# Expert rows: gate row applied inside the experts, combination and shift on VectorE alone, projection weights asked for behind the first rows

### What does this kernel compute?

```python
for i in range(DEPTH):                       # DEPTH = 2
    mod = cond @ ada_w[i] + ada_b[i]
    sh1, sc1, g1, sh2, sc2, g2 = jnp.split(mod, 6, axis=-1)
    h = modulate(rmsnorm(x, norm_g[i, 0]), sh1, sc1)     # h * (1 + sc1) + sh1
    y = conv_mixers(h, ...) if i % 2 == 0 else attn_mixers(h, ...)
    x = x + g1[:, None, :] * y
    h = modulate(rmsnorm(x, norm_g[i, 1]), sh2, sc2)
    x = x + g2[:, None, :] * hier_moe(h, ...)
return rmsnorm(x, final_norm_g)

# hier_moe: each token goes to 2 of 32 experts; rows are sorted into blocks of 128
def expert_block(args):
    xb, e = args
    return (jax.nn.silu(xb @ w_gate[e]) * (xb @ w_up[e])) @ w_down[e]
y_rows = y_rows * row_gate[:, None]          # then added up per token
```

### What does the change do?

VectorE's half of each expert product is multiplied by the gate row as it leaves PSUM, so behind the experts only columns 0 to 511 are still gated, on VectorE. GpSimd's gate products and shifts are gone: VectorE does the gating and the shift of all tiles, in a new order of calls. In the attention projection SyncE asks for the first slot of weights once the rows of tile 0 have landed, then for the shift row, then for the second slot; GpSimd starts the gathers of tile 1 when those of tile 0 have landed. ScalarE squares tile 0 ahead of splitting the first weights.

```diff
@@ expert phase, VectorE, down_rows
-                nc.vector.tensor_copy(y[:, par, BANK:D], down_bank(1)[:, :]).then_inc(y_by_dve, 1)
+                nc.vector.tensor_tensor(y[:, par, BANK:D], down_bank(1)[:, :], G["mod"][:, 5 * D + BANK:6 * D], ALU.mult).then_inc(y_by_dve, 1)
@@ Combine
-        if t not in self.on_pool:
-            dve.wait_ge(self.summed, t + 1)
-            self.nc.vector.tensor_tensor(u, u, self.gate_row, ALU.mult).then_inc(self.gated_by_dve, 1)
-
-    def gate_pool(self, pool, t):
-        u = self.rows[1][:, t, :]
-        pool.wait_ge(self.summed, t + 1)
-        self.nc.gpsimd.tensor_tensor(u, u, self.gate_row, ALU.mult).then_inc(self.gated_by_pool, 1)
+        dve.wait_ge(self.summed, t + 1)
+        self.nc.vector.tensor_tensor(u[:, 0:BANK], u[:, 0:BANK], self.gate_row, ALU.mult).then_inc(self.gated, 1)
@@ attention projection, SyncE
             mod_part(D, 2 * D).then_inc(mod_loaded[0], 16)
+            for k in range(TOP_E):
+                sp.wait_ge(combine.gathered[k][0], 16)
+            weights.load(sp, 1)
             mod_part(0, D).then_inc(mod_loaded[1], 16)
             weights.load(sp, Weights.RING)
@@ TensorE, turn_rows
-                if t == 0:
-                    pe.wait_ge(by_dve, 1)
-                else:
-                    pe.wait_ge(by_pool, t)
+                pe.wait_ge(shifted, t + 1)
@@ ScalarE
             combine.weigh(act, 0)
+            combine.square(act, 0)
             weights.split_high(act, 0, last_user)
-            combine.square(act, 0)
@@ GpSimd
-            combine.gather(pool, range(2))
+            combine.gather(pool, range(1))
+            for k in range(TOP_E):
+                pool.wait_ge(combine.gathered[k][0], 16)
+            combine.gather(pool, range(1, 2))
             pool.wait_ge(weights.loaded[0], weights.loads_done(0))
             combine.gather(pool, range(2, TT))
-            for t in range(1, TT):
-                shift_rows(t)
+            pool.wait_ge(shifted, TT)
@@ VectorE
             def scale_rows(t):
                 combine.scale(dve, t, rows[:, t, :], both[:, :]).then_inc(scaled, 1)
-                if t == 0:
-                    dve.wait_ge(scaled, 1)
-                    dve.wait_ge(mod_loaded[1], 16)
-                    V.tensor_tensor(rows[:, t, :], rows[:, t, :], shift, ALU.add).then_inc(by_dve, 1)
+                dve.wait_ge(scaled, t + 1)
+                dve.wait_ge(mod_loaded[1], 16)
+                V.tensor_tensor(rows[:, t, :], rows[:, t, :], shift, ALU.add).then_inc(shifted, 1)
...
             combine.add(dve, 0)
-            weights.split_low_dve(dve, 0)
             dve.wait_ge(gain_done, 1)
             scale_rows(0)
+            weights.split_low_dve(dve, 0)
             combine.sum(dve, 1)
+            combine.add(dve, 1)
             split.low_parts(dve, 0)
             weights.split_low_dve(dve, 1)
-            combine.add(dve, 1)
+            scale_rows(1)
             combine.sum(dve, 2)
-            scale_rows(1)
             combine.add(dve, 2)
+            split.low_parts(dve, 1)
             combine.sum(dve, 3)
-            split.low_parts(dve, 1)
             scale_rows(2)
@@ final phase
-        combine = Combine(nc, ph, G, gate_row, rows, [1, 3])
+        combine = Combine(nc, ph, G, gate_row, rows)
...
-            for t in (1, 3):
-                combine.gate_pool(pool, t)
...
             combine.sum(dve, 1)
+            combine.add(dve, 1)
             dve.wait_ge(loaded, 16)
             finish(0)
             combine.sum(dve, 2)
-            combine.add(dve, 1)
             combine.add(dve, 2)
             finish(1)
             combine.sum(dve, 3)
+            combine.add(dve, 3)
             finish(2)
-            combine.add(dve, 3)
             finish(3)
```

More of the change, by code:

```diff
@@ L2829, with __init__ @@
 class Combine:
-    def __init__(self, nc, ph, G, gate_row, rows, gate_on_pool, squares=None):
+    def __init__(self, nc, ph, G, gate_row, rows, squares=None):
         self.nc, self.G, self.gate_row, self.rows = nc, G, gate_row, rows
@@ L2836, in __init__ @@
         self.summed = ph.sem("rows_summed")
-        self.gated_by_pool = ph.sem("rows_gated_by_pool")
-        self.gated_by_dve = ph.sem("rows_gated_by_dve")
+        self.gated = ph.sem("rows_gated")
         self.added = ph.sem("rows_added")
@@ L2846, in __init__ @@
         self.inv_done = ph.sem("inv_done")
-        self.on_pool = gate_on_pool
     def gather(self, pool, tiles=range(TT)):
@@ L2863, in sum @@
         self.nc.vector.scalar_tensor_tensor(u, u, self.G["gate"][:, 1, t:t + 1], self.rows[0][:, t, :], ALU.mult, ALU.add).then_inc(self.summed, 1)
-        if t not in self.on_pool:
-            dve.wait_ge(self.summed, t + 1)
-            self.nc.vector.tensor_tensor(u, u, self.gate_row, ALU.mult).then_inc(self.gated_by_dve, 1)
-    def gate_pool(self, pool, t):
-        u = self.rows[1][:, t, :]
-        pool.wait_ge(self.summed, t + 1)
-        self.nc.gpsimd.tensor_tensor(u, u, self.gate_row, ALU.mult).then_inc(self.gated_by_pool, 1)
+        dve.wait_ge(self.summed, t + 1)
+        self.nc.vector.tensor_tensor(u[:, 0:BANK], u[:, 0:BANK], self.gate_row, ALU.mult).then_inc(self.gated, 1)
     def add(self, dve, t):
-        if t in self.on_pool:
-            dve.wait_ge(self.gated_by_pool, self.on_pool.index(t) + 1)
-        else:
-            dve.wait_ge(self.gated_by_dve, t + 1 - len([p for p in self.on_pool if p < t]))
+        dve.wait_ge(self.gated, t + 1)
         X = self.G["X"][:, t, :]
@@ L3184, in attn_project_phase @@
         scaled = ph.sem("scaled")
-        by_pool = ph.sem("shifted_by_pool")
-        by_dve = ph.sem("shifted_by_dve")
+        shifted = ph.sem("shifted")
         turned = ph.sem("turned")
-        combine = Combine(nc, ph, G, mod(5), room, [], squares)
+        combine = Combine(nc, ph, G, mod(5)[:, 0:BANK], room, squares)
         w_rows = ph.sb("w_index_rows", [IDX_HEADS, SEQ])
@@ L3976, in second_block @@
     moe(nc, 1, G, routers[1])
-    combine_final_phase(nc, G, mod(5))
+    combine_final_phase(nc, G, mod(5)[:, 0:BANK])
 def build(nc, d, parts, parts2):
```

### What did one profiled run look like?

How to read it: one execution, slowest core, us unless ns; L and a number is a source line. 1 busy time by engine, 2 the same in 40 slices (tenths; PEclk the granted TensorE clock), 3 DMA queues, 4 the chain that set the end, 5 groups by cost and what they waited for, 6 DMA issues and landing times. The chain is left out here.

```text
span 3263.8 us, 40653 instructions
## 1 busy us (share of the span) xinstructions
PE 2984.4 (91%) x14028; PEld 2409.3 (74%) x14028; DVE 2449.4 (75%) x2660; ACT 1419.0 (43%) x1704; POOL 416.4 (13%) x236
## 2 busy tenths in 40 slices
PE   7988999999989999779979999995988979999994
PEld 6766888877768788567767888883765767888883
DVE  4575898565667885667868999994677568999996
ACT  1242211022332110372327777773336227777774
POOL 0110122211101123100000000002323000000001
PEclk9998999999989999899969999997999969999997
DMA  4142764332425752263249999974312349999993
GB/s 167 65 162 75 244 212 146 112 128 78 162 65 195 230 171 103 91 168 91 74 144 382 384 369 377 388 297 151 103 51 88 106 164 386 380 378 384 390 384 134
DMA packets 346507, 667.25 MB, mean 204 GB/s; under 512 B 21937, under 2 KB 138605, under 8 KB 338173
## 3 DMA queue, kind: packets, MB, share of 16 engines
q1 hardware_dynamic: 339612, 642.58, 55.7%
q0 software_dynamic: 6752, 22.81, 2.0%
HBM read 612.20 MB, written 53.13 MB: 204 GB/s over the span
## 5 line engine op out<-in xcount | busy, mean ns | idle before, releaser
L2790 DVE TENSOR_TENSOR expert_w_low<-expert_w_raw,expert_w_high 128x2048 fp32r<-128x2048 f32 x290 | 663.4, 2289 | 65.9 <-ACT expert_w_high L2751 62.6
L2751 ACT CAST expert_w_high<-expert_w_raw 128x2048 fp32r<-128x2048 f32 x290 | 555.0, 1915 | 192.1 <-PE bank L144 180.8
L142 PE MATMUL bank<-expert_w_high,expert_x_high 128*128 128x512 f32 x928 | 379.5, 409 | 6.7 <-DVE expert_w_low L2790 4.5
L142 PE MATMUL bank<-first_XH,first_w_high 128*128 128x512 f32 (+1 forms) x944 | 369.4, 391 | 0.5 <-DVE first_w_low L222 0.5
L144 PE MATMUL bank<-expert_w_high,expert_x_low 128*128 128x512 f32 x928 | 365.2, 394 | 0.0
L143 PE MATMUL bank<-expert_w_low,expert_x_high 128*128 128x512 f32 x928 | 364.0, 392 | 0.0
L143 PE MATMUL bank<-first_XL,first_w_high 128*128 128x512 f32 (+1 forms) x944 | 363.0, 385 | 0.0
L144 PE MATMUL bank<-first_XH,first_w_low 128*128 128x512 f32 (+1 forms) x944 | 362.8, 384 | 0.0
L222 DVE TENSOR_TENSOR first_w_low<-first_w_raw,first_w_high 128x2048 fp32r<-128x2048 f32 (+2 forms) x94 | 287.1, 3054 | 3.2
L220 DVE CAST first_w_high<-first_w_raw 128x2048 fp32r<-128x2048 f32 (+2 forms) x94 | 111.6, 1188 | 171.4 <-PE bank L144 151.2
L2623 POOL DMA_INDIRECT expert_x_rows<-h_rows,slot_token x58 | 67.4, 1162 | 1258.3 <-PE bank L2656 854.0
(11 more groups left out here) (524 smaller groups left out, 5987.7 us busy)
## 6 DMA issues: line engine op xcount, KB each, us to landing
expert_w_raw<-in_moe_w_gate_dram SPq DMA_DIRECT2D x116, 1024.0 KB, 10.5
expert_w_raw<-in_moe_w_up_dram SPq DMA_DIRECT2D x116, 1024.0 KB, 13.1
expert_w_raw<-in_moe_w_down_dram SPq DMA_DIRECT2D x58, 1024.0 KB
modulation<-in_moe_w_down_dram SPq DMA_DIRECT2D x58, 1024.0 KB, 14.4
ffn_mod_w<-in_ada_w_dram SPq DMA_DIRECT2D x48, 1024.0 KB, 4.9
first_w_raw<-in_w_up_dram SPq DMA_DIRECT2D x88, 512.0 KB, 6.4
first_w_raw<-in_w_down_dram SPq DMA_DIRECT2D x22, 1024.0 KB, 4.8
first_w_raw<-in_w_in_dram SPq DMA_DIRECT2D x20, 1024.0 KB, 4.9
```

The costliest lines, as they stand in the source:

```text
L142: nc.tensor.matmul(out, rounded(st[0]), rounded(mv[0]), start=start, stop=False)
L2751: nc.scalar.copy(rounded(high[:, part_of(e, n), :]), weights.place(place)).then_inc(w_high, 1)
L2790: nc.vector.tensor_tensor(rounded(low[:, part_of(e, n), :]), weights.place(place), high[:, part_of(e, n), :], ALU.subtract).then_inc(w_spl ...
```

### What were the times without the change?

| | |
|---|---|
| median of three runs | 3265.83 us |
| profiled execution, its own time | 3265.62 us |
| its span in the profile | 3263.8 us |
| mean granted TensorE clock | 0.952 |
| TensorE busy | 2984.4 us (91%) |
| VectorE busy | 2449.4 us (75%) |
| ScalarE busy | 1419.0 us (43%) |
| GpSimd busy | 416.4 us (13%) |

### What did the forecast say?

The prediction took the two places where rows are combined to be what counts: 8 us less ahead of the attention projection and 5 us less in the last phase, 3265.8 - 13 = 3252.8, predicted as 3253 us, range 3248 to 3260.

### Did it help?

Change in run time: -0.29%.

| | before | changed |
|---|---|---|
| median | 3270.3 us (12 runs, 3265.82 to 3272.8) | 3261.02 us (12 runs, 3257.81 to 3263.9) |
| ratio | | 0.9971, 95% interval 0.9963 to 0.998 |
| profiled execution, its own time | 3265.62 us | 3261.5 us |
| its span | 3263.8 us | 3259.7 us |
| mean granted TensorE clock | 0.952 | 0.950 |

The change makes the kernel 0.29% faster (0.20% to 0.37%), 9.3 us by the medians, where 13 us were forecast. The kernel before was run nine more times and came out at 3269.5 to 3272.8 us, 2 to 7 us above the three runs that the prediction started from (3265.82 to 3267.26).

A forecast was written before the change was run, and what follows sets the result against it.

The forecast's parts named there:

- The product in the experts is free: Expert stage: multiplying a bank by an SBUF row takes 0.68 us like the copy, so the 58 blocks cost nothing more.
- the way to a slower kernel that the prediction named: Expert loop: the product delays each bank's release by 0.4 us in 58 blocks, +23 against -13, 3276 us; slower given 0.03.
- The final phase gives 5 us: Last phase, VectorE's chain: stretch by GpSimd's gating (about 2.1 and 0.3 us) goes, about 3 us of waits filled; -5 us.
- The first sum starts 2 us sooner: Ahead of the attention projection: first sum waited 3.6 us on gathers; with weights asked for behind them, 2 us sooner.
- From the first sum to the second turn 20 us instead of 25.9: Head of the attention projection: VectorE alone needs 20 us up to TensorE's second turn instead of 25.9, 6 saved.
- The savings that the prediction names: Head: gate products 0.65 instead of 1.23, a 1.2 addition moved ahead, shift 1.2 instead of 3.25, no third sum and gate.
- The weights then land at about 2233 and still come before VectorE wants them: Head: the 2 MB of weights, asked for behind the gathers, land at about 2233 us, before VectorE wants them.
- so what brings this turn forward moves all that follows: Head: values after TensorE's second turn ran almost gapless, so an earlier second turn moves everything behind it.
- the prediction's 8 us: Head of the attention projection: 6 us saved up to the second turn and 2 us at the first sum, together -8 us.
- Late weights would eat the 8 us: 3261.: Head: less extreme way to miss, late weights cancel the 8 us gained there, leaving 3261 us.
- The base: Time of the kernel before that the forecast subtracted from: 3265.8 us, from three runs of 3265.82 to 3267.26.

### Why was the prediction right in direction and too large in size?

The prediction said 3253 us, in a range of 3248 to 3260, 13 us less than before, of which 8 at the head of the attention projection and 5 in the final phase. Measured were 3261.0 us and 9.3 us less (ratio 0.9971, 0.9963 to 0.998); by one profile each 5.0 us in the final phase and 4.1 us at the head (65.7 to 61.6). The head is the stretch from ScalarE's last expert row of layer 0 to its split of the third weight slot; weights come in slots, called 0 and 1 for the first two; a turn is TensorE's transposition of a tile of 128 tokens, and a tile's high and low parts are what ScalarE and VectorE then split it into.

The main cause of the gain is that VectorE no longer shares this work with GpSimd: the final phase lost its stretched and waiting steps (5.0 us), and VectorE's own shift in a new order, with the small changes to ScalarE's and GpSimd's order that go with it, brought the head 4.0 us (65.1 us with the old order put back, 61.1 us with the new one and the weights asked for ahead as before). The main cause of the shortfall of 3.9 us at the head is weight slot 1, which landed late: 3.0 us of it were there at the second turn, 0.9 came behind it.

- **The product in the experts is free: right.** VectorE's copy of a bank took 0.68 us, its product of the same bank with a modulation row 0.68 us (58 each, 28 in layer 0 and 30 in layer 1), and layer 0's experts 469.6 and 468.0 us. With the whole head put back in the old order but the product kept, the kernel was still 0.22% faster than before, so the way to a slower kernel that the prediction named, a product that holds each bank longer, did not come about.
- **The final phase gives 5 us: right.** Its stretch went from 39.5 to 34.5 us, and from its first sum to the end of its last scaling 24.0 us became 18.6. GpSimd's gate product (2.34 us) had run beside a VectorE scaling that took 3.39 us; without it each scaling took 1.28. The Trainium skill, "SBUF — State Buffer", section "SBUF: two separate sides", says that a VectorE instruction with two SBUF inputs and a GpSimd instruction that reads SBUF exclude each other for a whole instruction. The trace agrees to about 0.2 us: the scaling began 0.03 us behind the product and took 3.39 us, where 2.34 and 1.28 come to 3.62, and 1.28 came back once GpSimd did no products.
- **The first sum starts 2 us sooner: too small.** With the weights asked for behind the first rows it started 3.4 us sooner (13.7 instead of 17.0 us behind the last expert row).
- **From the first sum to the second turn 20 us instead of 25.9: missed, by a wait that the sum left out.** It took 24.3 us, and 3.43 of these are VectorE's wait behind slot 1. The durations were nearly right: with both slots asked for at the head of the phase, so that neither was waited for, it took 20.4 us. The savings that the prediction names come to about 4.5 us by the rows of the kernel before (1.2 less for two gate products, 1.2 more for the addition, 2.05 less for the shift, 2.5 less for the third sum and gate), not to its 6; that run shows 5.5.
- **"The weights then land at about 2233 and still come before VectorE wants them": this step failed.** It holds for slot 0, not for slot 1. TensorE's second turn, predicted 8 us sooner, came 5.0 us sooner, since ScalarE stood 5.15 us before slot 1, with tile 0's high parts behind it in its order, and VectorE 3.43 us for those. Slot 1 was asked for at 2233.0 us and its split began at 2247.6. The DMA view of the changed kernel from 2232 to 2248 us shows why (40 slices of 0.4 us; queue 1 is SyncE's, queue 0 that of GpSimd's gathers):

```profile
DMA  0037889999999989999999999999999999999999
...
DMA packets 2079, 5.48 MB, mean 343 GB/s; under 512 B 169, under 2 KB 169, under 8 KB 2079
...
q1 hardware_dynamic: 1370, 2.87, 53.0%
q0 software_dynamic: 709, 2.61, 40.7%
```

  The engines are full for nearly all of it, and almost half of the bytes are the gathers of tiles 1 to 3. With those of tiles 2 and 3 held back slot 1 landed 2.5 us sooner (1.6 to 2.7 sooner against the four profiles with the order of transfers otherwise the same). The Trainium skill, "DMA: Bandwidth & Descriptors", section "Queues, rings and completion order", says that each DMA engine takes turns between the queues that have work; both queues moving bytes in this stretch agrees with that. Asking for the weights behind the first rows did not remove traffic, it moved the wait: with both slots asked for at the head of the phase the first sum came 3.5 us later, slot 1 was never waited for, and the head took 61.1 us, about as long as with the change (61.6). So the sooner first sum and the late slot 1 belong together, and the prediction counted only the first.
- **The values after the second turn ran almost without a gap, "so what brings this turn forward moves all that follows": failed in part.** From the second turn to the end of the head the old kernel took 22.8 us, the changed one 23.6. The tiles now hang on VectorE alone, and it put the sum of tile 3 ahead of tile 2's shift. TensorE, at full clock already, arrived first and stood 2.07 us; its granted clock then read 0.65 for 4 us, and the step from third to fourth turn took 8.05 us. With tile 2's scale and shift ahead of that sum the wait was 0.62 us, the clock stayed at 1.00, the step took 7.5 us, and the head took 58.9 us, 2.7 less, of which 2.0 behind the second turn.
- With both put right (tile 0's parts ahead of slot 1's split, tile 2's shift ahead of tile 3's sum) the head took 57.1 us; the prediction's 8 us come to 57.7 (65.7 less 8). That they are so near is in part luck: the second turn came at 35.5 us instead of 34.9, the rest took 21.6 us instead of 22.8, and slot 1 came 1.1 us sooner in this profile than in the one with tile 0's parts alone moved. But hardly anything of the missing 3.9 us is left over, about 0.5 us if slot 1 had come as late as there (an estimate): the sum left out one wait and one order.
- **"Late weights would eat the 8 us: 3261."** The prediction named this as a milder way to miss, and the measured median is 3261.0. The mechanism is the one that was found; the equal number is luck. Late weights took about 3 of the head's 8 us, not all of them, and of the 8 us between 3253 and 3261 the base has 4.5, as follows.
- **The base.** The prediction took 3265.8 us as the time before; with nine more runs, at 3269.5 to 3272.8 us, the median is 3270.3. The absolute time is therefore 4.5 us further off than the difference; 9.3 us less than the prediction's base would be 3256.5 us, inside its range, although the head gave half of what was forecast. Where those microseconds arise is open. What the profiles show is this: in the one before, layer 0's first expert row comes at 1743.8 us, in the seven changed kernels at 1747.9 to 1752.9, ahead of anything that the change touches. Against the changed kernel's profile (1750.3), 4.2 of the 6.5 us are there at the first block's first wide product (252.9 and 257.1 us), and from 210 to 250 us TensorE's granted clock reads 0.97 before, 0.83 in the changed kernel and 0.87 to 0.92 in the six others. One profile of the kernel before can't show whether its other runs look like these.

With the weights asked for ahead the median was 3257.15 us (0.9953, 0.9937 to 0.997), lower than the changed kernel's, though its head is only 0.4 us shorter. The two intervals overlap. Its stretch between head and final phase took 942.5 us, against 945.3, with the same instructions, and there the clock differed: see the last part.

### What carries over to other kernels?

A load moved behind another doesn't free the DMA engines: add up the bytes that are in flight until the last of them is wanted, and look for the engine whose program stands in order before it. Follow every slot of a ring, not only the first; here the first came in time and the second cost 3.4 us. When work is gathered on one engine, check its order against the consumer for each tile: a faster feeder of tile 1 only moved TensorE's wait to tile 2, and there a wait of 2 us and the lower clock behind it cost 2.0 us, by what the swapped order gave back behind the second turn.

### What did the hardware show that was not expected?

A wait of only 2.07 us of TensorE, in which it was busy for 1.93 of 4 us, was followed by 4 us at a mean granted clock of 0.65, that is, mostly at the lower of its two levels (1.2 GHz). The kernel with the weights asked for ahead had the same wait (2.07 us) and the same fall (0.63). Where the wait in this place was 0.6 to 0.8 us (four kernels) the clock stayed at 1.00. In two of these (the gathers held back, and tile 0's parts ahead) TensorE had entered the tile before at the lower clock, arrived later and so waited less: they went from third to fourth turn in 6.4 us instead of 8.05, so the slower start ended 1.6 us ahead.

But the length of a wait does not decide it. About 73 us behind the end of the head TensorE waits 2.71 us for ScalarE's `attn_room`, with the same products around it in the eight profiles. In the 10 us from 69 to 79 us it is busy 7.3 us in all of them, yet in three (the weights asked for ahead, the old head, tile 2's shift early) the granted clock reads 1.00 and 36 matmuls ran, in the five others 0.83 and 29. In these three the stretch between head and final phase took 942.5 us, in the others 943.9 to 945.3, and up to 2.9 us of that are there at layer 1's first expert row (438.1 to 438.3 us behind the head, against 439.6 to 441.0). Why the same wait is followed once by a fall and once not stays open. So a difference of up to 3 us between two single profiles of this kernel can come from the clock in a stretch that neither change touches.
